# The layer input's gate as four rounded weight tiles ahead of the expert gathering, expert weights in eighteen turning homes, a rounded router, and two roots taken earlier

**Trace summary.** How to read it: one execution, slowest core, us unless ns; L and a number is a source line. 1 busy time by engine, 2 the same in 40 slices (tenths; PEclk the granted TensorE clock), 3 DMA queues, 4 the chain that set the end, 5 groups by cost and what they waited for, 6 DMA issues and landing times.

```text
span 1461.2 us, 20738 instructions
## 1 busy us (share of the span) xinstructions
PE 1427.4 (98%) x8376; PEld 1160.9 (79%) x8376; DVE 915.0 (63%) x1510; ACT 710.1 (49%) x1185; POOL 51.7 (4%) x116
## 2 busy tenths in 40 slices
PE   8999999999999999999999999998999999999995
PEld 7888888888888988889888888888899997445441
DVE  7666678766676765567667666668989695121123
ACT  7445456455554544545755555545557663112111
POOL 0000000000000000000022000001000031000000
PEclk9999999999999999999999999999999999999998
DMA  9754554564545555544335645553553479999997
GB/s 345 281 199 173 194 205 149 201 231 174 201 178 194 205 189 205 183 152 180 130 132 228 252 174 198 178 189 121 175 199 119 149 298 408 385 403 422 418 421 299
DMA packets 50198, 333.78 MB, mean 228 GB/s; under 512 B 5808, under 2 KB 6064, under 8 KB 12208
## 3 DMA queue, kind: packets, MB, share of 16 engines
q1 hardware_dynamic: 48512, 322.55, 58.7%
q10 hardware_dynamic: 1584, 9.83, 1.8%
HBM read 331.31 MB, written 1.05 MB: 227 GB/s over the span
## 4 chain that ended last, share of the span: by engine, by line
PE 88%; DVE 5%; ACT 2%; POOL 2%; SPq 1%; issue 1%; DMA 1%; DVEq 0%; POOLq 0%; ACTq 0%
PE psw L602 55%; PE psy L602 31%; DVE wlo L1928 2%; PE psw L605 2%; SPq L2869 1%; DMA hold<-in_we 1%; ACT whi L1355 1%; POOL r L2788 0%; DVE x L2020 0%; DVE kT L2319 0%; ACT ar L1355 0%; DVE xs L1937 0%; DVE x L2033 0%; ACT gb L1477 0%; DMA ar<-in_xT 0%
## 5 line engine op out<-in xcount | busy, mean ns | idle before, releaser
L602 PE MATMUL psw<-xs,whi 128*128 128x512 f32 (+2 forms) x2160 | 650.3, 366 | 6.5 <-DVE wlo L1928 6.5
L1928 DVE TENSOR_TENSOR wlo<-raw,whi 128x1024 fp32r<-128x1024 f32 (+4 forms) x415 | 477.2, 1194 | 77.5 <-ACT whi L1355 72.6
L602 PE MATMUL psw<-xs,wlo 128*128 128x256 f32 x1848 | 484.3, 280 | 0.0
L602 PEld LDWEIGHTS psw<-xs,whi 128*128 128x128 f32 (+1 forms) x2160 | 375.9, 189 | 61.7 <-DVE wlo L1928 6.5
L1355 ACT ACTIVATE whi<-raw 128x1024 fp32r<-128x1024 f32 (+4 forms) x415 | 402.2, 1024 | 8.0 <-PE psy L602 5.2
L602 PEld LDWEIGHTS psw<-xs,wlo 128*128 128x128 f32 x1848 | 350.0, 190 | 17.3
L1355 ACT ACTIVATE hf<-psw 128x256 f32<-128x256 f32 x90 | 34.1, 385 | 211.9 <-PE psw L602 211.7
L1973 DVE TENSOR_TENSOR hf<-hf,psw 128x256 f32<-128x256 f32 x82 | 34.1, 420 | 146.8 <-ACT hf L1355 146.8
L1355 ACT ACTIVATE ar<-psw 128x256 f32<-128x256 f32 (+2 forms) x141 | 60.1, 430 | 126.3 <-PE psw L602 124.2
L602 PE MATMUL psy<-whi,hhi 128*128 128x512 f32 x352 | 111.2, 390 | 0.0
L602 PE MATMUL psy<-whi,hlo 128*128 128x512 f32 x352 | 111.0, 389 | 0.0
(11 more groups left out here) (347 smaller groups left out, 1788.3 us busy)
## 6 DMA issues: line engine op xcount, KB each, us to landing
raw<-in_ws SPq DMA_DIRECT2D x189, 1024.0 KB, 4.8
hold<-in_we SPq DMA_DIRECT2D x47, 1024.0 KB, 11.3
raw<-in_we SPq DMA_DIRECT2D x22, 1024.0 KB, 10.4
ar<-in_we SPq DMA_DIRECT2D x20, 1024.0 KB, 11.7
gb<-in_ln ACTq DMA_DIRECT2D x7, 1024.0 KB, 5.2
raw<-in_ws SPq DMA_DIRECT2D x9, 768.0 KB, 4.1
raw<-in_ws SPq DMA_DIRECT2D x4, 672.0 KB, 4.0
raw<-in_ws SPq DMA_DIRECT2D x8, 256.0 KB, 6.8
```

Source lines behind the costliest of these rows:

```text
L602: return e.matmul(o, l, rr, start=start, stop=stop)
L1928: e.tensor_tensor(wlo[i % NS][:, c0:c1], raw_t[slot[i]][:, c0:c1], whi[i % NS][:, c0:c1].bitcast(f32), ALU.subtract).then_inc(*made.up((i, ...
```

**Starting point.**

| | before |
|---|---|
| median of 3 runs | 1463.46 us (1463.41 to 1464.67) |
| profiled execution, its own time | 1463.02 us |
| span of its trace | 1461.2 us, 20738 instructions |
| PE busy | 1427.4 us, 98% |
| PE weight loads busy | 1160.9 us, 79% |
| DVE busy | 915.0 us, 63% |
| ACT busy | 710.1 us, 49% |
| POOL busy | 51.7 us, 4% |
| bytes moved by DMA | 333.78 MB, mean 228 GB/s |
| mean granted PE clock | 0.992 of full speed |

**Reference program.**

```python
h = layer_norm_2(DEEPNORM_ALPHA_2 * h + y, ln1_g[i], ln1_b[i])        # y: the mixer's output, ends in @ w_out
e = jnp.matmul(p[i], ple_proj[i]) * jax.nn.sigmoid(jnp.matmul(h, ple_gate[i]))   # the layer input and its gate
m = moe_ffn(h, w_router, router_bias, exp_w_up[i], exp_w_down[i])
h = layer_norm_2(DEEPNORM_ALPHA_2 * h + m + e, ln2_g[i], ln2_b[i])

def moe_ffn(h, ...):   # 16 experts of width 512, 2 per token, both from the best of 4 groups
    aff = jax.nn.sigmoid(jnp.matmul(xt, w_router))
    # top-2 choice on aff + bias, weights aff / sum; each expert: silu(x @ gate) * (x @ up) @ down
```

**Patch.**

1. `ple_gate_2` joins the main stream as four tiles behind `ple_proj_2`; it is computed by `big_rows` (three products) ahead of the gathering. `in_wg`, `gate_part`, `GATE_AT`, `xT7` and `pg` go.
2. The router's weights are rounded (`wr_hi`, `wr_lo`, in `gsel`) and the router takes three products from `xhi`/`xlo`. `turned(7, t)` therefore rounds like every other: ACT writes `xhi`, DVE `xlo`. The router's transfer stands ahead of the last gate tile's, still behind `merged 3`. ACT and DVE round the router's weights ahead of `layer_norm(7)`.
3. The expert transfers have 18 turning homes and one used once. The four early ones are all in `ar`; then come `hold` buffers of `w_out_2`, `r`, `gb`, `hs`, the four `raw` buffers of the gate tiles, their `hold` buffers, and last the home of `pp`, which opens at `enriched 1`. The last norm has buffers of its own (`r8`, `gb8`) in `mhi`/`mlo`.
4. POOL takes the two roots of `layer_norm(7)` ahead of its set-up.
5. DVE adds the gated input once, ahead of the experts' additions (`opened`, `enriched`); tile rests stand between the steps of `route` and `placing`.
6. In the attention loop the reciprocal of a head comes at the end of its own step.

```diff
+    rows("ple_gate_2", (0,), 8, 0, D)
-WSLOTS = 15
+WSLOTS = 18
-ONCE = (0, 8, 12, 17)
+ONCE = (9,)
-GATES = 4
-GATE_AT = {3: 1, 4: 2, 5: 3}
...
+        r8 = nc.alloc_sbuf_tensor_at("r8", [128, 2, D], f32, offset=ms_at)
+        gb8 = nc.alloc_sbuf_tensor_at("gb8", [128, 2 * D], f32, offset=ms_at + 4 * 2 * D)
...
+        m_ple = out2_0 + 4
+        m_gate = [m_ple + 1 + j for j in range(4)]
+        hslot, hprior = [i % NS for i in range(main_tiles)], [i - NS if i >= NS else None for i in range(main_tiles)]
+        for i, before in zip(m_gate, (out2_0 + 1, m_ple, m_gate[0], m_gate[1])):
+            hslot[i], hprior[i] = hslot[before], before
...
+        pp = blocks(held(out2_0 + 2)[0], D)
+        wslots = [ar[:, TILE * i:TILE * (i + 1)] for i in range(4)]
+        wslots += [held(out2_0 + 2)[1], *held(out2_0 + 3), r[:, :, :].rearrange("p t d -> p (t d)"), gbv]
+        wslots += [raw[slot[i]][:, :] for i in m_gate] + held(m_gate[2]) + held(m_gate[3]) + [held(out2_0 + 2)[0]]
+        wslot_after = ["early"] * 4 + [("tile", out2_0 + 2), ("tile", out2_0 + 3), ("tile", out2_0 + 3), "r", "gb"]
+        wslot_after += [("raw", i) for i in m_gate] + [("tile", m_gate[2])] * 2 + [("tile", m_gate[3])] * 2 + ["pp"]
...
             def affinities(t):
...
+                need.wait_ge(*dve.at("wr"))
                 for k in range(8):
-                    need.wait_ge(*act.at("xT7", t, k // 4))
-                    ins = mm(b[:, 16 * t:16 * t + 16], xT7[:, k, 128 * t:128 * t + 128], wr[:, k, :], k == 0, k == 7)
+                    x_rows(7, t)(k)
+                    xh, xl = [z[:, k, 128 * t:128 * t + 128] for z in (xhi, xlo)]
+                    o = b[:, 16 * t:16 * t + 16]
+                    mm(o, xh, wr_hi[:, k, :], k == 0, False)
+                    mm(o, xh, wr_lo[:, k, :], False, False)
+                    ins = mm(o, xl, wr_hi[:, k, :], False, k == 7)
...
             turned(7, 0)
             w = Tile("ple_proj_2")
...
+            turned(7, 1)
             affinities(0)
...
-            gate_part(0, 0)
-            gate_part(0, 1, 2, placing)
+            big_rows("pleg", "ple_gate_2", 4, xhi, xlo, lambda j, k: x_rows(7)(k), hook={2: placing}, first_amid=[(0, lambda: affinities(1))])
...
# ACT, after its part of w_out_2
+            need.wait_ge(*router_in.at("router"))
+            copy(gsel[:, 0, 0:128], flat3(wr)).then_inc(*act.up(("wrhi",)))
             square(7, 0)
             turned(7, 0)
             square(7, 1)
...
+            w.upto(m_gate[1])
             tokens(1)
             need.wait_ge(*pe.at("bank", ("router",)))
             e.activation(aff, ...)
+            w.upto(m_gate[2])
+            w.upto(m_gate[3])
+            for t in range(2):
+                for i in range(2):
+                    b = place["y", "pleg", 2 * t + i]
+                    need.wait_ge(*pe.at("y", "pleg", t, i))
+                    e.activation(b[:, :], b[:, :], ACT.Sigmoid).then_inc(*act.up(("pleg", t, i)))
...
# DVE, attention loop
             for step in range(12):
-                if 0 <= step - 2 < 8:
-                    reciprocals(step - 2)
                 if 0 <= step - 1 < 8:
                     scores(step - 1)
                 conv_some(4 if 0 < step < 9 else 5)
+                if 0 <= step - 1 < 8:
+                    reciprocals(step - 1)
                 gate_half()
...
# DVE, after the mixer
+            need.wait_ge(*act.at("wrhi"))
+            e.tensor_tensor(gsel[:, 1, 0:128], flat3(wr), gsel[:, 0, 0:128].bitcast(f32), ALU.subtract).then_inc(*dve.up(("wr",)))
-            layer_norm(7, "out2", False, gb_in.at("gb", 6), [lambda: w.tile(1)])
+            layer_norm(7, "out2", False, gb_in.at("gb", 6), [lambda: w.upto(m_gate[0])])
+            w.upto(m_gate[1])
...
+            def opened(t):
+                for i in range(2):
+                    need.wait_ge(*act.at("pleg", t, i))
+                    need.wait_ge(*act.at("pp", t, i))
+                    o = half_of(pp, t, i)
+                    e.tensor_tensor(o, o, place["y", "pleg", 2 * t + i][:, :], ALU.mult).then_inc(*dve.up(("opened", t, i), took(("y", "pleg", 2 * t + i))))
+
+            def enriched(t):
...
+                e.scalar_tensor_tensor(out=x[:, t, :], in0=x[:, t, :], scalar=ALPHA2, in1=pp[:, t, :], op0=ALU.mult,
+                                       op1=ALU.add).then_inc(*dve.up(("enriched", t), ("added", t)))
+
+            def first_jobs():
+                experts(0, main, None)
+                opened(0)
+
             route()                  # with w.upto(m_gate[2]) after the choice of the group
+            shares()
+            w.upto(m_gate[3])
+            tokens(0, 1)
             placing(first_jobs)
+            opened(1)
+            for t in range(2):
+                enriched(t)
...
# POOL, after `desc`
+            for t in range(2):
+                rstd_of(7, t)
...
# SP, in the loop over the main tiles
+                if i == m_gate[3]:
+                    need.wait_ge(*dve.at("merged", 3))
+                    e.dma_start(wr, blocks(A["wr"][:, :], NEXP)).then_inc(*router_in.up(("router",)))
                 load(i)
...
-            need.wait_ge(*dve.at("merged", 3))
-            e.dma_start(wr, blocks(A["wr"][:, :], NEXP)).then_inc(*router_in.up(("router",)))
-            for i in (*range(4, 8), 9, 10, 11, 13, 14, 8, 15, 17, 16, 18, 12, *range(19, len(etiles[0]))):
+            for i in range(4, len(etiles[0])):
                 load_expert(0, i)
```

More of the change, by code:

```diff
@@ L179, in parts @@
             order.extend((n, q, j) for j in js for q in job_columns(n))
-    def gate(*cs):
-        order.extend(("gate", 0, c) for c in cs if gated)
-    gate(0)
     parts(0, 0, 1, 2, 3, 4, 5)
@@ L1152, in tensor @@
             turned(7, 0)
             w = Tile("ple_proj_2")
-            def embedded(t, n):
-                b = bank("ple", t, n)
-                rows_of(w, t, hhi[:, 0, :, :], hlo[:, 0, :, :], 0, [(b[:, :], 512 * n, 512 * n + 512)], True, True,
-                        lambda k: need.wait_ge(*dve.at("pT")), [[("bank", ("ple", t, n))] + ([w.used()] if t and n else [])])
-            embedded(0, 0)
-            embedded(0, 1)
+            for t in range(2):
+                for n in range(2):
+                    b = claim(4 + 2 * t + n, "ple", t, n)
+                    rows_of(w, t, hhi[:, 0, :, :], hlo[:, 0, :, :], 0, [(b[:, :], 512 * n, 512 * n + 512)], True, True,
+                            lambda k: need.wait_ge(*dve.at("pT")), [[("bank", ("ple", t, n))] + ([w.used()] if t and n else [])])
@@ L1283, in scatter_last @@
                         ins.then_inc(*s.pe.up(("back", v, n, i, t)))
-                def gate(c):
-                    for t in range(2 if v == 0 else 0):
-                        gate_part(c, t)
                 gather(0)
@@ L1360, in round_tile @@
                 if i >= NS:
-                    need.wait_ge(*pe.at("tile", i - NS))
+                    need.wait_ge(*pe.at("tile", hprior[i]))
                 for n in range(len(part_cuts(t)) - 1):
@@ L1809, in tokens @@
                 copy(tok_hi[:, t, :], x[:, t, :]).then_inc(*act.up(("tokhi", t)))
-            def gate_part(c):
-                need.wait_ge(*pe.at("bank", ("pleg", c)))
-                if c:
-                    need.wait_ge(*dve.at("opened", c - 1))
-                e.activation(pg, blocks(place["pleg", c][:, :], T), ACT.Sigmoid).then_inc(*act.up(took(("pleg", c)), ("pg", c)))
             embedded(0, 0)
+            embedded(0, 1)
             tokens(0)
-            embedded(0, 1)
+            embedded(1, 0)
+            embedded(1, 1)
             turned(7, 1)
-            embedded(1, 0)
+            w.upto(m_gate[1])
             tokens(1)
@@ L2695, in first_halves, with no_halves @@
                     last_add(t, 0, s)
+            def no_halves():
+                for t in range(2):
+                    e.memset(rsum[:, t, 0:1], 0.0).then_inc(*dve.up(("r", 8, t, 0)))
             def last_norm():
@@ L2836, in gpsimd @@
                             channel_multiplier=1).then_inc(*pool.up(("sel16",)))
-            for t in range(2):
-                rstd_of(7, t)
             pool.mark("end")
@@ L2959, in sync @@
             need.met = met
+            need.wait_ge(*pe.at("bank", ("gather", 0, GROUPS - 1, 3)))
+            e.dma_start(gb8[:, :], A["ln"][8:9, :].broadcast_to((128, 2 * D))).then_inc(*last_in.up(("gb", 8)))
             ov = out[0].rearrange("(t p) d -> p t d", p=128)
```

170 lines of the change are left out of this document (47 added, 123 removed).

**Estimate beforehand.** The prediction took the last expert tile's landing, set by DMA idle time, as the bound. Idle sum gave +2.8 us, tile count +1.0; it took +1.2, tail 0: span 1462.4, median 1464.6 us, range 1457 to 1472.

**Effect.** The edit hardly moved the run time (+0.36%).

| | before | after |
|---|---|---|
| median of 7 runs each | 1463.05 us (1460.96 to 1464.67) | 1468.46 us (1465.99 to 1469.01) |
| ratio | | 1.0036 [1.0027, 1.0046] |
| span of the trace | 1461.2 us | 1466.7 us |
| first issue into a home of the experts | 1164.3 us | 1162.3 us |
| first matmul of the gathering | 1229.1 us | 1247.1 us |

The change costs 5.4 us, more than the 0.2% that a measurement tells from nothing. The forecast was +1.2 us; the time lies in its range of 1457 to 1472, in the part of "slower". The whole difference stands before the last landing.

The account below looks back on a forecast made before the run.

Parts of the forecast that it names:

- The reciprocals: Attention loop: reciprocals ahead of the weight tile's rest bring everything up to the mixer's end 0 to 1.3 us earlier, 1.0 taken.
- The router's weights ahead of the norm, and the roots: Before the last layer's norm: DVE waits 3.0 us for `wr`, the earlier roots save 3.2 us; counted as 0.
- PE up to the gathering: From the first transposes to the gathering PE takes 35.9 us without waiting; the gathering begins at 1245.1 instead of 1229.1.
- PE in the experts: Experts' loop: without gate parts 1 to 3 PE saves 20.7 us, but waits for the tiles in the end.
- Homes: Expert transfers: homes open until `enriched 1` at 1252.5; engines idle 19.2 us instead of 16.4, last landing about 1.2 us later.
- Rival A: 1226 to 1254: DVE opens homes late, `enriched 1` after 1255 and 5 to 6 us late, 1470 us; chance 0.25.
- its own sign: Last expert tile lands at 1449; the forecast is wrong if it lands before 1446 or after 1452.
- the sum of the DMA engines' idle time: From 1164 us to the last landing: idle 16.4 us before, 19.2 after; alone it gave +2.8 us at the end.
- the count: Behind 1254: 78 tiles left at 2.497 us each land at 1449.0 against 1448.0, +1.0 us; +1.2 was taken.
- A2: The 16 us later gathering costs in full, the eighteen homes covering nothing: 1479 us; chance 0.05.
- B: PE sets the time: the DMA engines catch up and the end follows PE's saving of 5 us, 1458.5 us; chance 0.23.
- C: Short wait for `wr`, landed by 1203: norm and homes from 1212 on up to 2.5 us earlier, 1462 us; chance 0.47 with the forecast.

Follow-up runs that it names:

- e3: The kernel before with only the new order of the reciprocals and the roots ahead of POOL's set-up; 1460.46 us, ratio 0.9984.
- e2: The changed kernel with both roundings of the router's weights moved behind the first half's norm; 1466.45 us, ratio 1.0023.
- e4: The kernel before with two expert tile transfers moved ahead of SP's wait for `merged 3` and the router's transfer; 1462.13 us, ratio 1.0000.
- e7: The kernel before with gate part 0 multiplied twice, ahead of the gathering (6.9 us more of PE); 1469.71 us, ratio 1.0055.
- e8: The kernel before with gate part 1 multiplied twice, in job 3 inside the experts' loop (6.9 us more of PE); 1469.65 us, ratio 1.0051.
- e9: The kernel before with gate part 3 moved from job 5 to job 6 of the experts' loop; 1461.27 us, ratio 0.9996.
- e10: e3 with gate parts 1, 2 and 3 one job later each (jobs 4, 5 and 6), against the kernel before; 1460.41 us, ratio 0.9984.
- e1: The changed kernel with the router's first 24 matmuls one product earlier, apart from the turning; 1469.51 us, ratio 1.0047 against before.
- e5: The changed kernel with the router in four portions of 12 matmuls between wide products; 1467.11 us, ratio 1.0037 against before.
- e11: The changed kernel with the edits of e2 and e5 together; 1470.64 us, ratio 1.0051 against before.
- e6: The changed kernel with only the gate's high-by-high product, the two products with the rests left out; 1466.36 us, ratio 1.0026 against before.

**Why the prediction was right or wrong.**

**The reciprocals**: -1.0 forecast, -1.3 measured (e3), the upper bound.

**The router's weights ahead of the norm, and the roots**: `wr` issued at 1198.2 (forecast 1200.2), landed at 1202.9 (1205), DVE stood 3.2 us (3.0). The 2 us are those by which everything began earlier. The scaling of the first half began 44.9 us after the first issue into a home, in before 45.0 (the prediction's 1209.36 is that beginning, not the moment at which the half is ready), and PE's first transposes stand at the same distance from that issue as before (45.8 us): net 0, as forecast. e2 shows that without the wait 1.4 us more were to be had.

**PE up to the gathering**: 35.9 us forecast, 39.0 measured. The other terms held to 0.4 us in all; the gate's 96 wide matmuls took 25.3 us from start to start instead of 21.8. What the sum lacked is the clock at 0.50 behind the narrow matmuls, on which the gate's first tile ran. The gathering came at 1247.1 instead of 1245.1, since the trace began 2.0 us earlier and not 1.0.

**PE in the experts**: gaps after 1390 and none before, as forecast. From 1380 to 1420 it was busy 35.5 of 40 us, all of the gaps behind 1400.

**Homes**: `enriched 1` at 1253.8 against 1252.5. The forecast's time counts from before's start; after began 2.0 us earlier, so against the first issue this is 3.3 us late, about what the lower clock had cost PE ahead of it. Rival A expected such a delay from DVE, and its sign (later than 1255) wasn't reached. The raw homes of gate tiles 2 and 3 were filled from 1233.4 and 1240.3 (forecast 1231 and 1238). How much of this is DVE's own no run separates.

**By its own sign the mechanism was wrong.** The prediction called itself wrong if the last landing came after 1452; it came at 1453.5. That the time lies in the range is owed to the width given to rival A, whose sign did not come: on the number this was luck.

**The step that failed is the one on which the end hung**: the sum of the DMA engines' idle time ("Hence one sum decides: how long the DMA engines idle between 1164 us ... and the last landing"), and the count that was put in its place. From the first issue to the last landing, before and after, and the two stretches around the new hole, again before and after:

```profile
1164.33:1448.00 283.67, 275.17 (x1672) 151.54 (x1670) 97.83 (x197) 71.39 (x104) 17.51 (x64) 0.99 0.96 393
1162.33:1453.50 291.17, 275.33 (x1656) 149.92 (x1654) 109.02 (x210) 71.72 (x107) 18.58 (x64) 0.96 0.94 383
...
1226.00:1236.00 10.00, 10.00 (x67) 7.62 (x68) 7.46 (x27) 3.42 (x6) 0.00 (x0) 1.00 1.02 423
1236.00:1256.00 20.00, 20.00 (x132) 9.78 (x130) 4.42 (x21) 3.48 (x6) 0.00 (x0) 1.00 0.94 376
...
1226.00:1236.00 10.00, 10.00 (x40) 8.11 (x39) 5.81 (x24) 2.75 (x3) 0.00 (x0) 0.85 0.22 63
1236.00:1256.00 20.00, 20.00 (x113) 14.75 (x113) 16.14 (x38) 6.41 (x11) 0.00 (x0) 1.00 0.80 306
```

Both moved 111.5 MB, 265.4 us at 420 GB/s. So the engines lost 18.2 us before and 25.7 after: +7.5, less the 2.0 us of the earlier start, is the 5.5 us of the landing. As bookkeeping the sum holds in every run; the forecast had 16.4 and 20.2, so +3.8 less 1.0. The holes from 1226 to 1256 were sized at 4.5 + 4 + 1.6 = 10.1 us and measured 13.9. And the sum doesn't say which hole costs: e4 filled 5 us of the first one, the same idle time came back ahead of the release, and the end stayed.

The count, from which the forecast took its +1.2, compared two different things: 78 tiles at full rate (194.8 us, to 1449.0) with a measured 1448.0. The same count for before gives 1236.6 + 81 x 2.497 = 1438.9, and so +10 instead of +1.0. Its start (1254.2) was within 0.2 us of the release of after. But the landing came 199.1 us behind that, not 194.8: 83.0 MB moved where 78 tiles are 81.8, among the rest a tile still on the way at the release (it landed at 1256.4) and the start of the last norm's `gb8` (issued at 1449.3), and they moved at 417 GB/s and not at 420.

What tells the variants apart is when the release comes and how long the transfers behind it take. From release to landing, before (its row stands under e4) moved 211.43 us x 407 GB/s = 86.1 MB behind the release, and after:

```profile
1254.40:1453.50 199.10, 184.22 (x1126) 71.33 (x1122) 39.03 (x88) 23.18 (x39) 0.00 (x0) 0.97 1.01 417
```

199.10 x 417 = 83.0 MB. By this mark the 5.5 us are made up as follows. The figures are those of the two traces, so this says where the time went and forecasts nothing:

- release 17.8 us later: +17.8;
- 3.0 MB less behind it: 77 tiles are issued behind the release instead of 81, since the four gate tiles are no longer among those that share the nineteen homes, which is 4.2 MB, while some 1 MB more of other transfers falls into the stretch (83.0 less 80.8, against 86.1 less 85.0): -7.2 at 420 GB/s;
- the rest at 417 instead of 407 GB/s: (211.4 - 86.1/0.42) - (199.1 - 83.0/0.42) = 6.4 - 1.5, so -4.9 (the figures are rounded). The gate's parts in the loop don't explain this. What before lost, it lost up to 1300 (381 GB/s), and gate part 1 begins at 1320.0, where the engines were full. That only one home is used once instead of four, so that nearly each of the first nineteen tiles hands its home on, would fit; no run has the order of the homes alone, so this stays open.

Together +5.7, against 5.5 in the landing. With my own gathering (1245.1) and the two distances as measured in after, in hindsight, the landing would be 1245.1 + 7.3 + 199.1 = 1451.5. So of the 4.3 us by which it was missed (1449.2 forecast), about 2.3 lie behind the release and 2.0 in the later gathering.

**The rivals.** A2, to which I gave 0.05, had the mechanism: the late start counts in full, 17.8 us of it. Its price (1479) was too high, for it gave no credit for the transfers that no longer lie behind the release, nor for their fuller rate. e7 is its clean case: 5.3 us later release than before, and a landing 5.2 later; against the release of e4, with which it shares the start, 7.1 and 6.8. B had two pieces: the 381 GB/s went (423 from 1256 to 1300), and PE's pace does count in before's loop (e8). But the end followed the transfers, not PE's saving: of the 20.7 us that PE no longer spends behind the release the landing shows at most 12.3, and e9 and e10 give no sign that a part of it was worth anything. C had its number (`wr` landed at 1202.9) and not its gain: the trace was 2.0 us ahead, and DVE's wait was 3.2 us all the same.

The Trainium skill (Perfetto Trace Analysis, Optimization Strategy) has it that a kernel whose busiest engine changes over time may gain from interleaving these regimes. The direction agrees: a change that takes three gate parts out of the stretch of full DMA engines is slower by 0.36%. It is no proof of the rule, for the change has five other parts, and no run here moves the gate alone.

**What to carry to other kernels.**

When all buffers have been issued before the consumer gives the first one back, filling an earlier hole of the DMA engines gives nothing (e4); date the end from the first release, and add the bytes behind it at the rate of that stretch. If you count both kernels, count them the same way, and never a full rate against a measured time. Full engines on both sides say nothing about which of them has a reserve: doubling 7 us of the consumer's work costs one run and tells what more work costs (here 7 us, with the DMA share at 1.01). What less work gives needs a run of its own (here e9 and e10, nothing that shows). Work moved from behind such a release to before it cost its full length here, and gave back part of it.

**What was unexpected of the hardware.**

In after, the granted PE clock fell from 1.00 to 0.50 (2.4 to 1.2 GHz) for some 3 us behind each of the two runs of 24 matmuls of 16 columns, though PE showed 2.00 of 2 us busy before and in them. In e1 and e2 it fell behind the second run alone, with runs of 12 not at all in e5, but in e11, after a stretch of 2 us with PE busy for 0.93. In e1 and e5 just such stretches (0.89 and 0.96 us of 2, from 1218) had no fall right behind them, so PE's waiting alone doesn't explain it, and what does stays open. In e6 it fell once more after PE had been busy for 3.13 of 6 us, there for some 10 us, and this gave back 5 of the 7 us that the shorter gate had won.
